# Two output projections and their second norm taken one block later, and squares summed by ScalarE's accumulator

**Profile.** How to read it: one execution, slowest core, us unless ns; L and a number is a source line. 1 busy time by engine, 2 the same in 40 slices (tenths; PEclk the granted TensorE clock), 3 DMA queues, 4 the chain that set the end, 5 groups by cost and what they waited for, 6 DMA issues and landing times.

```text
span 829.1 us, 13127 instructions; the slowest of 8 cores (817.6 to 829.1 us)
## 1 busy us (share of the span) xinstructions
PE 753.2 (91%) x4404; PEld 394.7 (48%) x4404; DVE 504.3 (61%) x814; ACT 319.7 (39%) x563; POOL 196.5 (24%) x266
## 2 busy tenths in 40 slices
PE   2577598968899989999999999999999999999996
PEld 1333344534354444444455445756666644444442
DVE  8587979899965658952475575222222235667665
ACT  3558585767638338634633623211111100000000
POOL 5523522353133224220323211211100001011100
PEclk9999799899999999999999999999999999999998
DMA  6899660647388665454446842999954063233211
GB/s 174 186 168 169 181 179 6 179 96 160 98 191 192 116 149 122 127 131 83 103 99 125 176 138 75 216 182 189 193 93 75 3 228 106 102 103 131 76 61 67
DMA packets 49874, 108.81 MB, mean 131 GB/s; under 512 B 7432, under 2 KB 25608, under 8 KB 49296
## 3 DMA queue, kind: packets, MB, share of 16 engines
q0 software_dynamic: 11456, 39.59, 29.8%
q1 hardware_dynamic: 33024, 63.53, 24.7%
q10 hardware_dynamic: 5328, 4.85, 1.8%
HBM read 114.99 MB, written 32.61 MB: 178 GB/s over the span
## 4 chain that ended last, share of the span: by engine, by line
PE 72%; DMA 9%; DVE 8%; ACT 5%; issue 4%; POOL 1%; SPq 0%; DVEq 0%; ACTq 0%; POOLq 0%
PE ps L941 36%; PE ps L1128 18%; PE ps L766 5%; PE ps L813 4%; PE ps L779 3%; DMA h_d<-s_X 3%; DMA s_win<-w_in 3%; DMA s_wgu<-wgu 2%; PE ps L789 1%; DVE s_bst L1569 1%; PE ps L925 1%; DVE s_X L1617 1%; DVE s_X L1613 1%; DVE s_U L1660 1%; DMA s_hTf<-sg 1%
## 5 line engine op out<-in xcount | busy, mean ns | idle before, releaser
L941 PE MATMUL ps<-s_hT,s_wgu 128*128 128x512 bf16 (+3 forms) x1760 | 320.1, 342 | 7.1 <-DMA s_wgu<-wgu 5.9
L941 PEld LDWEIGHTS ps<-s_hT,s_wgu 128*128 128x128 bf16 x1760 | 172.8, 99 | 145.0 <-issue 17.3
L1128 PE MATMUL ps<-s_wd,s_gT 128*128 128x512 bf16 x704 | 152.3, 379 | 1.0 <-DVE s_gT L1814 1.0
L1387 ACT ACTIVATE s_stmp<-ps 128x512 f32<-128x512 f32 (+3 forms) x110 | 56.6, 514 | 156.3 <-PE ps L941 146.6
L1814 DVE TENSOR_TENSOR s_gT<-s_stmp,ps 128x346 bf16<-128x346 f32 (+3 forms) x73 | 38.8, 532 | 126.0 <-PE ps L941 124.7
L1128 PEld LDWEIGHTS ps<-s_wd,s_gT 128*128 128x128 bf16 x704 | 68.7, 98 | 84.2 <-issue 1.6
L766 PE MATMUL ps<-s_hT,s_win 128*128 128x512 bf16 (+1 forms) x448 | 95.1, 368 | 3.9 <-DMA s_win<-w_in 3.9
L630 POOL DMA_DIRECT2D s_wgu<-wgu x50 | 28.3, 565 | 197.0 <-PE ps L941 140.7
L1814 DVE TENSOR_TENSOR s_gst<-s_stmp,ps 128x512 bf16<-128x512 f32 x37 | 25.3, 685 | 80.4 <-ACT s_stmp L1387 38.6
L766 PEld LDWEIGHTS ps<-s_hT,s_win 128*128 128x128 bf16 x448 | 40.5, 102 | 53.0 <-issue 15.3
L779 PE MATMUL ps<-s_win,s_hT 128*128 128x512 bf16 x256 | 62.1, 393 | 1.5 <-ACT s_gt L1283 1.3
(11 more groups left out here) (184 smaller groups left out, 914.3 us busy)
## 6 DMA issues: line engine op xcount, KB each, us to landing
s_wgu<-wgu POOLq DMA_DIRECT2D x50, 512.0 KB, 7.9
s_dres<-h_d SPq DMA_DIRECT2D x16, 512.0 KB, 3.8
y_p<-s_dres SPq DMA_DIRECT2D x32, 256.0 KB, 2.2
s_X<-xp SPq DMA_DIRECT2D x14, 512.0 KB, 4.7
h_d<-s_X SPq DMA_DIRECT2D x14, 512.0 KB, 5.0
h_d<-s_Rr SPq DMA_DIRECT2D x14, 512.0 KB, 5.7
s_Rr<-h_d SPq DMA_DIRECT2D x12, 512.0 KB, 4.4
s_wd<-wd POOLq DMA_DIRECT2D x11, 512.0 KB, 15.2
```

The lines of the kernel that those rows point to most:

```text
L941: m = e.matmul(ps[:, b, 0:N], lhsT=wgu[:, x, g, k, :], rhs=hT[:, k, c0:c0 + N], start=(k == 0), stop=(k == 7))
L1128: t = e.matmul(ps[0:P, b, :], lhsT=gT[:, f, c0:c0 + P], rhs=wd[:, f, 512 * half:512 * half + 512], start=(f == 0), stop=(f == NF - 1))
L1387: e.activation(out=stmp[:, 0:N], in_=ps[:, M.bank("gu", f, t, 0), 0:N], func=AF.Silu).then_inc(*up("act_done", "ev", "gu", f, t, 0))
```

**Starting point.**

- time, median of 3 runs: 829.2 us (827.65 to 830.63)
- the profiled execution: its time: 830.64 us
- its span (slowest core, core 4): 829.1 us
- spans of the other cores: 817.6 to 826.0 us
- TensorE busy: 753.2 us, 91%
- VectorE busy: 504.3 us, 61%
- ScalarE busy: 319.7 us, 39%
- GpSimd busy: 196.5 us, 24%
- mean granted TensorE clock, core 4: 0.971

**Reference program.**

```python
proj = h @ w_in                       # x_lru | g_lru | q | k | v | g_gla | a_lr
u, conv_new = _causal_conv(x_lru, conv_buf, conv_w, conv_b)
hs, lru_hT = _rg_lru(u, ...)          # gated recurrence, 512 channels
y_lru = hs * gelu(g_lru)
o, s = _gla_chunks(q, k, v, log_a, s0, chunk)      # 4 heads, dk 64, dv 128
o = o * rsqrt(mean(o * o, -1) + RMS_EPS)           # per head of 128
y_gla = (o * gn_g) * silu(g_gla)
mix = concat([y_lru, y_gla]) @ w_out
h = layer_norm(ALPHA * h + mix, ln1_g, ln1_b)
ffn = (silu(h @ wg) * (h @ wu)) @ wd
h = layer_norm(ALPHA * h + ffn, ln2_g, ln2_b)
```

**Patch.** In the second block (n = 1) the output projections of tiles 2 and 3, their residual sums and statistics, the second norm of tile 2, and the transposition of tile 1 are no longer done. They are done in the third block (n = 2), ahead of its first gate/up product, together with the norm of tile 3, which was there before. One load of the sample values, `load_vb(1, 1)`, goes ahead of `spill_h1(2)` in the queue. `evV(1, ...)` issues nothing, before and after, as ScalarE evicts all of these tiles. Besides, in all four blocks, the sum of squares of each head is no longer a VectorE reduction over a square written out by ScalarE: ScalarE squares each head on its own with `accum_out`, and VectorE only adds the epsilon to four numbers.

```diff
@@ -486,9 +486,9 @@
         load_r(4)
         spill_h(12)
         load_x(14)
+        load_vb(1, 1)
         spill_h1(2)
         load_r(5)
-        load_vb(1, 1)
 
         store_S(1, 0)
         spill_h1(3)
@@ -662,7 +662,7 @@
             w.wait_ge(*at("ssq", g))
             if g >= 2:
                 w.wait_ge(*at("ytok", g - 2))
-            e.tensor_tensor(out=rms[:, g % 2, :], in0=ssq[:, g % 2, :], in1=nhalf[:, 0:1].to_broadcast([128, 4]), op=ALU.pow).then_inc(
+            e.tensor_tensor(out=rms[:, g % 2, :], in0=rms[:, g % 2, :], in1=nhalf[:, 0:1].to_broadcast([128, 4]), op=ALU.pow).then_inc(
                 *up("pool_done", "rms", g))
             w.wait_ge(*at("rms", g))
             w.wait_ge(*at("osg", g))
@@ -681,6 +681,9 @@
                 rstd(1, 16)
             ub(n, 0)
             ub(n, 1)
+            if n == 2:
+                rstd(1, 2)
+                rstd(1, 3)
             if nx:
                 rstd(0, t_of(n + 1, 0))
             ub(n, 2)
@@ -712,7 +715,7 @@
                 M.same(("osm", "hl"), ("hl", 3, 3))
             load_at(n, "h3")
             ytk(4 * n + 1)
-            if n >= 1:
+            if n >= 2:
                 rstd(1, p + 2)
             load_at(n, "y1")
             if nx:
@@ -981,7 +984,11 @@
                 if c == 0:
                     zproj(n, 0)
                     zproj(n, 1)
-                if c == 2 and n >= 2:
+                if n == 2 and c < 2:
+                    wout(2 + c)
+                if n == 2 and c == 1:
+                    T(1, 1)
+                if c == 2 and n == 3:
                     T(1, p - 2)
             for hp in range(2):
                 if n == 0:
@@ -992,12 +999,16 @@
                     if n == 0:
                         b = room(nm + "s", hp)
                         proj(wt, 0, 128, small, ps[:, b, 0:32], nm + "s", hp)
-                if hp == 0 and n >= 2:
+                if n == 2 and hp == 0:
+                    T(1, 2)
+                if hp == 0 and n == 3:
                     T(1, p - 1)
             fill(n, "k")
             gates(n, 0)
             if n >= 1:
                 wout(p)
+            if n == 2:
+                T(1, 3)
             gates(n, 1)
             fill(n, "w0")
             if n == 0:
@@ -1059,17 +1070,18 @@
                 if i == 1:
                     if nx:
                         T(0, t_of(n + 1, 1))
+                    if n >= 2:
+                        wout(p + 2)
                     if n >= 1:
-                        wout(p + 2)
                         T(1, p)
                     fill(n, "c1")
                 if i == 2:
                     yt(4 * n)
                 if i == 3:
-                    if n >= 1:
+                    if n >= 2:
                         wout(p + 3)
                     yt(4 * n + 1)
-            if n >= 1:
+            if n >= 2:
                 T(1, p + 1)
             if n == 0:
                 w.wait_ge(*at("win", 7))
@@ -1331,8 +1343,12 @@
                 w.wait_ge(*at("ssq", g - 1))
             if g == 8:
                 w.wait_ge(*at("ysg"))
-            e.activation(out=osh[:, :, 0:128], in_=ps[:, M.bank("o", g), :].rearrange("p (h v) -> p h v", v=128), func=AF.Square,
-                         scale=128.0 ** -0.5).then_inc(*up("act_done", "osq", g))
+            if g >= 2:
+                w.wait_ge(*at("ms", g - 2))
+            for h in range(4):
+                t = e.activation(out=osh[:, h, 0:128], in_=ps[:, M.bank("o", g), 128 * h:128 * h + 128], func=AF.Square,
+                                 scale=128.0 ** -0.5, accum_out=ssq[:, g % 2, h:h + 1])
+            t.then_inc(*up("act_done", "osq", g))
 
         def state(g):
 
@@ -1400,19 +1416,25 @@
             zexp(n, 0)
             xl(n, 1)
             zexp(n, 1)
-            if n >= 2:
+            if n == 3:
                 cast(1, p - 1)
             xl(n, 2)
             if n >= 2:
-                evA(1, p - 2)
+                evA(1, p - 2 if n == 3 else 1)
             xl(n, 3)
             exps(n, 0)
+            if n == 2:
+                cast(1, 2)
             exps(n, 1)
             if n >= 2:
-                evA(1, p - 1)
+                evA(1, p - 1 if n == 3 else 2)
+            if n == 2:
+                cast(1, 3)
             fill(n, "k")
             tanh(n, 0)
             tanh(n, 1)
+            if n == 2:
+                evA(1, 3)
             fill(n, "w0")
             vev(4 * n)
             vev(4 * n + 1)
@@ -1549,7 +1571,6 @@
         e.memset(qB[64:128, :, 0, :], 0.0).then_inc(*up("dve_done", "zero", "q"))
         e.memset(ktm[:, :, 64:128], 0.0).then_inc(*up("dve_done", "zero", "ktm"))
         e.memset(ktok[:, :, 64:128], 0.0).then_inc(*up("dve_done", "zero", "kt"))
-        e.memset(osh[:, :, 128:129], RMS_EPS).then_inc(*up("dve_done", "rmse"))
         e.memset(cmask[:], 1.0).then_inc(*up("dve_done", "cm1"))
         w.wait_ge(*at("cm1"))
         e.memset(cmask[:, 32:544].rearrange("p (i c) -> p i c", c=128)[:, :, 0:1], 0.0).then_inc(*up("dve_done", "cmask"))
@@ -1782,11 +1803,11 @@
 
         def rsum(g):
             w.wait_ge(*at("osq", g))
-            if g == 0:
-                w.wait_ge(*at("rmse"))
             if g >= 2:
-                w.wait_ge(*at("rms", g - 2))
-            e.tensor_reduce(out=ssq[:, g % 2, :], in_=osh[:, :, 0:129], axis=mybir.AxisListType.X, op=ALU.add).then_inc(*up("dve_done", "ssq", g))
+                w.wait_ge(*at("ytok", g - 2))
+            e.tensor_scalar(out=rms[:, g % 2, :], in0=ssq[:, g % 2, :], scalar1=RMS_EPS, scalar2=None, op0=ALU.add).then_inc(
+                *up("dve_done", "ssq", g))
+            M.same(("ms", g), ("ssq", g))
 
         def osg(g):
             w.wait_ge(*at("sgt", g))
@@ -1848,14 +1869,18 @@
             cums(n, 0)
             conv(n, 1)
             cums(n, 1)
-            if n >= 2:
-                evV(1, p - 2)
+            if n == 2:
+                mix(2)
             conv(n, 2)
+            if n == 2:
+                mix(3)
             qk(n, 0)
+            if n == 2:
+                fin(1, 2)
             conv(n, 3)
-            if n >= 2:
-                evV(1, p - 1)
             qk(n, 1)
+            if n == 2:
+                fin(1, 3)
             if n in (1, 2):
                 samp_kv(n - 1, 1)
             if nx:
@@ -1929,8 +1954,7 @@
                     if nx:
                         evV(0, t_of(n + 1, 1))
                         stats(0, t_of(n + 1, 2))
-                    if n >= 1:
-                        evV(1, p)
+                    if n >= 2:
                         mix(p + 2)
                     lscan(n, 3)
                     fill(n, "c1")
@@ -1952,10 +1976,8 @@
                 fin(0, t_of(n + 1, 3))
             yl(n, 0)
             fill(n, "gg0")
-            if n >= 1:
-                evV(1, p + 1)
             yl(n, 1)
-            if n >= 1:
+            if n >= 2:
                 fin(1, p + 2)
             if n == 3:
                 fin(1, 11)
```

**Forecast.** VectorE was taken to bind until the third block's first gate/up products, TensorE after 224 us. Minus 2 (idle filled), minus 4 (reductions), plus 4 (squares) gave minus 2 us: 827.5 us, range 821 to 833.

**Effect.** The kernel now needs 1.5% more time.

The changed kernel takes 841.1 us (median of 4 runs, 840.41 to 841.85) against 828.7 us before: ratio 1.0147, 95% interval 1.0125 to 1.0169. It is slower by about 12 us. The prediction was 827.5 us with a range of 821 to 833. Some executions fall in a slower state, in which cores show a lower granted clock; medians here are of all runs, while ratios, their intervals and means over the runs leave those out, so that a ratio need not be the quotient of two medians.

What follows compares the result with a forecast made beforehand.

Steps and rivals of the forecast that it cites:

- That VectorE binds the second block and the third block's head: From 113 to 224 us VectorE is the bound, busy 103.2 of 111 us, against TensorE's 95.1.
- That the head would grow by the same 8 us that leave the second block: Third block up to its first gate/up product: grows by the 8 us the second block loses, so the move sums to zero.
- The work itself: VectorE's moved work: residual sums and statistics 2 x 2.7, one normalization 2.7, together 8 us, put ahead of the sample-state update.
- That the second block would shrink by 8 us: Second block: two residual sums with statistics and one normalization leave VectorE, 8 us less.
- That 2 us of idle time would be filled, since the moved pieces need no fresh ScalarE result: Second block and third block's head: the moved work fills 2 of VectorE's 7.8 us idle, a gain of 2 us.
- The squares: First two blocks: shorter VectorE reductions save 4 us; ScalarE's four squares take 1 us more each time, 4 us exposed.
- The strongest way to the other side: Both early blocks: longer squares wholly exposed, 8 us lost against 4 saved, no idle filled, 833 us; slower by over 0.3%: 0.26.

**Why the prediction was wrong.**

The main cause of the outcome: in the third block's head, its part up to TensorE's first gate/up product, the moved chain (norm, cast, transposition, eviction of tiles 2 and 3, with their output projections ahead) was put into queues where work that others needed stood behind it. The same work with each of these links put ahead of, or behind, what it had got in the way of took 831.1 us, ratio 1.0018, where the change as made has 1.0147. About 1.3 of the 1.5% are order. By the mean span of the eight cores over the runs it is 10.9 of 13.1 us (822.7 before, 835.8 changed, 824.9 with the looser order), and the head alone became 10.4 us shorter.

**That VectorE binds the second block and the third block's head** was right for the head. VectorE was busy 21.02 of 22.44 us in it. With twelve statistics passes (7.4 us) that nothing needs added there and nothing else, the head grew by 6.8 us and the time by 0.88%. For the second block it held in part: see below.

**That the head would grow by the same 8 us that leave the second block** is the step that failed. It grew by 20.9 us (22.4 to 43.4, mean of eight cores). The prediction counted VectorE's busy time and took for granted that VectorE would stay busy. It did not follow the moved tiles through the other queues, and there lay 10.4 us:

- TensorE's queue had tile 2's transposition ahead of the last q and k projections. It waited 8.4 us for tile 2's norm and cast, VectorE then waited 3.46 us for the projections, and the head became 3.9 us shorter (43.4 to 39.4) once transposition and cast were put behind them. The stop also cost clock: TensorE's granted clock was 1.00 up to the wait and 0.50 in its later part, and the 16 projection matmuls behind it took 5.63 us, where 16 took 3.62 us in the kernel before.
- ScalarE's queue had tile 3's eviction behind four tanh and their table load. The first gate/up product reads all four tiles, so it waited 3.6 us; directly behind the cast the eviction gave back 2.7 us (39.4 to 36.8).
- The two moved projections stood ahead of the x projections that feed VectorE's convolutions (VectorE idle 2.6 us), and tile 3's norm stood behind the last convolution and q/k step. With both loosened the head fell by 3.8 us more, to 33.0; the two were not tried one by one.

The stretches ahead of the 8.4 us wait, of the wait and of the projections behind it, changed kernel, core 5 (length, then busy time and count of TensorE, weight loads, VectorE, ScalarE, GpSimd; granted clock; DMA share; GB/s):

```profile
195.44:214.80 19.36, 19.36 (x92) 8.85 (x90) 15.44 (x29) 12.44 (x26) 3.67 (x4) 1.00 0.63 133
214.80:219.00 4.20, 0.07 (x1) 0.00 (x0) 4.04 (x8) 0.24 (x1) 0.80 (x2) 0.87 0.01 2
219.00:224.00 5.00, 0.77 (x8) 0.80 (x9) 4.68 (x6) 1.97 (x4) 0.00 (x0) 0.50 0.24 99
224.00:229.70 5.70, 5.70 (x20) 2.20 (x18) 1.69 (x3) 1.25 (x2) 0.00 (x0) 0.64 0.30 97
229.70:235.00 5.30, 4.39 (x27) 2.12 (x26) 5.10 (x11) 1.82 (x2) 0.00 (x0) 1.00 0.00 0
```

TensorE computes nothing from 214.87 to 223.23 us; from 219 to 224 us its clock stands at 0.50, which is 1.2 of 2.4 GHz, and it is back at 1.00 from 229.7 us on, after 5.7 us of matmuls at 0.64 on average. The Trainium skill, "TensorE: Matmul & The Clock Gate", section "What's actually happening", calls half rate the default that activity releases; this trace agrees, with 0.50 after standing still and 1.00 after the matmuls behind it. That nothing overtook the waiting transposition is also a rule of the Trainium skill: "Perfetto Trace Analysis", section "Tensor Engine Instruction (MATMUL, LD_WEIGHTS)", gives TensorE's queue only a limited reorder, of weight loads past matmuls, and ScalarE and VectorE none. The runs agree: the last q and k projections began at 224.04 us, behind the transposition; with the transposition put behind them they ran without a pause after the first pair and were done at 217.98 us.

**The work itself** was under-counted as well. It was taken that VectorE's last sample update (2.2 us) ends the head before the change; in the trace before, the first gate/up product began at 223.63 us and that update at 224.12. Tile 3's norm stood at the block's start then, and the product waited only for VectorE's last q step. With tile 3's chain late in the head, the update too falls ahead of the product. So VectorE's busy time in the head rose by 10.2 us (21.02 to 31.18, loosest order), not 8. Whether all of it had to lengthen the head stays open: in that loosest order tile 3's cast was done at 224.26 us and its transposition still stood until 227.60 behind an output projection.

**That the second block would shrink by 8 us** was too much. With the move alone, the old squares put back, it shrank by 4.6 us (86.7 to 82.1). With the squares too it shrank by 5.6: on the slowest cores VectorE's busy time fell by 9.0 us (80.90 to 71.87), but its idle time rose from 5.9 to 10.4 us, so VectorE alone did not set this block's length. The moved work thus took 4.6 us out of one place and, with the move alone, put 20.7 into the other.

**That 2 us of idle time would be filled, since the moved pieces need no fresh ScalarE result**, looked at the wrong end of the pieces. What goes into them was ready; what came out of them was waited for.

**The squares** were priced at nothing net (4 us saved, 4 us exposed). Alone they made the kernel faster, 827.6 against 830.0 us, ratio 0.9974 (0.9950 to 0.9998). One size was off: four squares with accumulator reads take 1.12 us and not 1.6, so they are 0.5 us longer than the one square of 0.59, not 1 us. That the exposure was smaller for this reason was not tested by itself; the second block became 1.0 us shorter. The strongest way to the other side, which the prediction saw in this longer square at 833 us, was therefore the wrong one; the loss came from the move.

What stays open: putting only tile 2's transposition and cast later took 3.9 us off the head, but its time (ratio 1.0177, 1.0125 to 1.0229) showed no gain, and the mean of the eight cores fell by only 0.8 us. The rest of the third block varied by 10 us between cores in that execution (96.5 to 106.6), and by 9 us before the change (96.3 to 105.1). The cores with the longest stretch waited longer for gate/up weights there (3.8 us against none, before the change 5.9 against 1.4), with a granted clock of 0.92 against 0.97 (0.94 against 0.98). What makes one core's weights later than another's, and whether it hid the gain, no run shows.

**What to carry to other kernels.**

When a chain is moved into another stage, busy times of the bound engine need not give its whole price: here they gave half. Follow each link of it (norm, cast, transposition, eviction) to its place in every in-order queue, and ask what stands behind it there and whether the bound engine is fed by that. Ask also whether a consumer in the new stage needed only the early part before, and now needs the last link.

**What the runs showed of the hardware.**

- An activation with `accum_out` appears as two instructions in ScalarE's timeline: the activation (0.26 to 0.29 us for 128 columns) and a read of the accumulator (0.20 to 0.22 us). They overlap, so that four pairs started 0.25 us apart and took 1.12 us, where one square of 512 columns took 0.59 us.
- Independent statistics passes of 512 columns on VectorE, listed at 0.68 us each, ran at 0.61 us back to back (four in 2.45 us). A sum by the listed mean is 10% too high there.
- An 8.4 us stop of TensorE was followed by 16 matmuls of 512 columns in 5.63 instead of 3.62 us, with a granted clock of 0.50 late in the stop, 0.64 in the 5.7 us of matmuls behind it and 1.00 after them.
